# Inverse root mean squares of x: on five columns and spread by products, or on all partitions at once

### What is the reference?

```python
def rmsnorm(x, g):
    xf = x.astype(jnp.float32)
    y = xf * lax.rsqrt(jnp.mean(xf * xf, axis=-1, keepdims=True) + RMS_EPS)
    return (y * g.astype(jnp.float32)).astype(x.dtype)

h = rmsnorm(x, g_pre)
qa, ka, va, fa, za, qb, kb, vb, zb, ga, gb = jnp.split(h @ w_in, cuts, axis=-1)
logf = jax.nn.log_sigmoid(fa.astype(jnp.float32) + b_f.astype(jnp.float32))
o_a, o_b, state = attend(qa, ka, va, logf, qb, kb, vb, rel_bias)
...
merged = jax.nn.sigmoid(ga) * u_a + jax.nn.sigmoid(gb) * u_b
x = x + rmsnorm(merged @ w_out, g_post)
x = x + jax.nn.sigmoid(x @ w_ple_gate) * rmsnorm(p_i @ w_ple, g_ple)
```

### Which lines change?

One float32 product of a 128x128 matrix of ones with each half of `sq_sum` leaves the sums on all 128 partitions. VectorE scales them, ScalarE takes the square root of the whole 128x514 tile, and VectorE takes the reciprocal and does one refining step; the result is `rs_bc` itself. The per-token column `rs` of the core's own tokens is made from it by one small product in the middle of VA0. ScalarE's root stands in its queue ahead of the copies of "f".

```diff
--- before.py
+++ after.py
@@ -710,20 +710,13 @@
             def mean_squares():
                 pe.wait_ge(S["const"], 16)
                 pe.wait_ge(S["acc"], DC - 1)
-                b = open_turn("ms")
-                for i, c0 in enumerate((0, P, 2 * P, 3 * P, NT - P)):
-                    ins = mm(b[:, i:i + 1], sq_sum[:, c0:c0 + P], ones[:, 0:1], start=True, stop=True)
-                ins.then_inc(S["use"], 1)
-
-            def inverse_roots():
-
-                pe.wait_ge(S["root"], 1)
-                b0, b1 = open_score("rs0"), open_score("rs1")
-                spread(b0[:, 0:P], rs[:, 0:1])
-                spread(b0[:, P:2 * P], rs[:, 1:2]).then_inc(S["score"], 1)
-                spread(b1[:, 0:P], rs[:, 2:3])
-                spread(b1[:, P:2 * P], rs[:, 3:4])
-                mm(b1[:, 2 * P:2 * P + 2], rs[:, 4:5].to_broadcast([P, P]), ident[:, P - 2:P], start=True, stop=True).then_inc(S["score"], 1)
+                for name, (lo, hi) in zip(("rs0", "rs1"), HALVES):
+                    mm(open_score(name)[:, 0:hi - lo], ones, sq_sum[:, lo:hi], start=True, stop=True).then_inc(S["score"], 1)
+
+            def own_roots():
+
+                pe.wait_ge(S["rsbc"], 1)
+                mm(open_turn("ms")[0:OWN, 0:1], rs_bc[0:1, 0:OWN], ones[0:1, 0:1], start=True, stop=True).then_inc(S["use"], 1)
 
             def first_projections():
 
@@ -750,7 +743,7 @@
                         b = open_job(job)
                         for c in range(DC):
                             if job == "VA0b" and c == DC // 2:
-                                inverse_roots()
+                                own_roots()
                             ins = product(b[:, 0:hi - lo], stationary(n0, c), (h_hi[:, c, lo:hi], h_lo[:, c, lo:hi]), c == 0, c == DC - 1)
                         ins.then_inc(S["job"], 1)
                     return
@@ -1049,6 +1042,9 @@
                 af(sq[c % 2][:, :] if c else sq_sum[:, :], xT[:, c, :], ACT.Square).then_inc(S["sq"], 1)
             for n in range(1, FIRST):
                 hi_part(n)
+            af(st_a[:, 3:4], st_a[:, 3:4], ACT.Sqrt)
+            act.wait_ge(S["ms"], 1)
+            af(rs_bc[:, :], sq[0][:, :], ACT.Sqrt).then_inc(S["root"], 1)
 
             def queries(turn, q, qs, n):
                 b = grid(turned(act, turn), n)
@@ -1126,6 +1122,7 @@
                         free(af(fx[:, lo:hi], written(act, job)[0:AH, 0:hi - lo], ACT.Copy), job)
                 elif s in ("QA", "QB", "QZ", "zA"):
                     i = ("QA", "QB", "QZ", "zA").index(s)
+                    moved(act, "ms")
                     free(af(own_tok[:, i, :], written(act, s)[0:OWN, :], ACT.Copy, scale=rs_own), s)
                 elif s == "KO":
                     free(af(kvO_tok[:, :], written(act, s)[0:OWN, :], ACT.Copy, scale=rs_own), s)
@@ -1209,22 +1206,6 @@
                 dve.wait_ge(S["hi"], n + 1)
                 V.tensor_tensor(lo_of(n)[:, :], raw(n)[:, :], hi_of(n)[:, :].bitcast(F32), ALU.subtract).then_inc(S["lo_v"], 1)
 
-            def first_guess(v, y, t):
-
-                link(V.tensor_scalar(t.bitcast(I32), v.bitcast(I32), 1, None, ALU.logical_shift_right))
-                link(V.tensor_scalar(y.bitcast(I32), t.bitcast(I32), -1, 0x5F3759DF, ALU.mult, ALU.add))
-
-            def inverse_root(v, y, t, done):
-
-                first_guess(v, y, t)
-                for i in range(3):
-                    link(V.scalar_tensor_tensor(t, v, -0.5, y, ALU.mult, ALU.mult))
-                    link(V.tensor_tensor(t, t, y, ALU.mult))
-                    last = V.scalar_tensor_tensor(y, t, 1.5, y, ALU.add, ALU.mult)
-                    if i < 2:
-                        link(last)
-                last.then_inc(done, 1)
-
             V.memset(kv_past[:, 0, 0:GRP // 2 + P], 1.0).then_inc(S["blank"], 1)
             V.memset(neg_max[:, :, :], 0.0)
             V.memset(den[:, :, :], 0.0)
@@ -1259,19 +1240,24 @@
 
             def roots():
 
-                b = turned(dve, "ms")
-                used(V.tensor_scalar(ms[:, :], b[:, 0:KB + 1], 1.0 / D, EPS, ALU.mult, ALU.add), "ms")
-                moved(dve, "ms")
+                v, y, t = sq[0][:, :], rs_bc[:, :], sq[1][:, :]
+                for i, (lo, hi) in enumerate(HALVES):
+                    b = scored(dve, f"rs{i}")
+                    V.tensor_scalar(v[:, lo:hi], b[:, 0:hi - lo], 1.0 / D, EPS, ALU.mult, ALU.add).then_inc(s_scf[i], 1)
+                for i in range(2):
+                    dve.wait_ge(s_scf[i], 1)
                 link(V.memset(st_a[:, 0:1], 0.0))
                 V.memset(st_a[:, 1:2], 0.0).then_inc(S["ms"], 1)
-                inverse_root(ms[:, :], rs[:, :], rt[:, :], S["root"])
+                dve.wait_ge(S["root"], 1)
+                link(V.reciprocal(y, y))
+                link(V.scalar_tensor_tensor(t, v, -0.5, y, ALU.mult, ALU.mult))
+                link(V.tensor_tensor(t, t, y, ALU.mult))
+                V.scalar_tensor_tensor(y, t, 1.5, y, ALU.add, ALU.mult).then_inc(S["rsbc"], 1)
+                dve.wait_ge(S["rsbc"], 1)
 
             def roots_out():
-                for i, (lo, hi) in enumerate(((0, 2 * P), (2 * P, NT))):
-                    b = scored(dve, f"rs{i}")
-                    V.tensor_copy(rs_bc[:, lo:hi], b[:, 0:hi - lo]).then_inc(s_scf[i], 1)
-                for i in range(2):
-                    dve.wait_ge(s_scf[i], 1)
+
+                used(V.tensor_copy(rs[0:OWN, 0:1], turned(dve, "ms")[0:OWN, 0:1]), "ms")
 
             def forget():
                 dve.wait_ge(S["small"], 48)
@@ -1496,10 +1482,12 @@
                 if s == "ms":
                     roots()
                 elif s == "rs":
-                    roots_out()
                     narrow_out("KA0")
                     forget()
                     page_rows()
+                elif s == "VA0":
+                    narrow_out(s)
+                    roots_out()
                 elif s in NARROW and s != "KA0":
                     narrow_out(s)
                     if s == "VA3":
```

### What does the profiler show before the change?

One profiled execution on the slowest core, in us unless ns is written; L12 is line 12 of the kernel. 1 busy time (PEld: TensorE's weight loads), 2 busy tenths in 40 slices (PEclk: granted clock), 3 DMA queues, 4 the chain that ended last, 5 costly groups with the idle time before them and its releaser, 6 DMA issues.

```text
span 235.1 us, 3735 instructions; the slowest of 8 cores (231.1 to 235.1 us)
## 1 busy us (share of the span) xinstructions
PE 222.6 (95%) x1400; PEld 170.6 (73%) x1400; DVE 167.8 (71%) x297; ACT 128.4 (55%) x193; POOL 49.1 (21%) x68
## 2 busy tenths in 40 slices
PE   7599999989999999989999999998899999999994
PEld 6388966964799698769969988985566265565673
DVE  1495797997963742675463978766997459999895
ACT  3685458805703824372453338629388249698371
POOL 2030338405760014838600000000000003000000
PEclk9769999997999999999999999999997999999999
DMA  4998658946987893799998999993845998991001
GB/s 90 275 287 284 195 166 247 276 167 163 325 268 203 198 343 93 228 299 257 189 152 252 330 270 341 321 332 100 328 162 117 323 343 235 270 347 32 3 0 46
DMA packets 17846, 52.06 MB, mean 221 GB/s; under 512 B 4905, under 2 KB 5165, under 8 KB 17684
## 3 DMA queue, kind: packets, MB, share of 16 engines
q1 hardware_dynamic: 14836, 43.12, 60.3%
q0 software_dynamic: 2704, 8.67, 14.8%
q10 hardware_dynamic: 288, 0.04, 0.1%
HBM read 50.82 MB, written 3.35 MB: 230 GB/s over the span
## 4 chain that ended last, share of the span: by engine, by line
PE 70%; DVE 19%; ACT 4%; issue 3%; DMA 3%; SPq 0%; DVEq 0%; ACTq 0%
PE pj L663 55%; DVE w_lo L1210 8%; DMA w_raw<-in_w 3%; ACT w_hi L1030 2%; PE tr L1011 2%; PE tr L903 2%; PE sc L861 2%; PE tr L838 1%; PE tr L850 1%; DVE probT L1360 1%; PE tr L884 1%; ACT merged L1086 1%; PE sc L874 1%; DVE prob L1353 1%; PE pj L687 1%
## 5 line engine op out<-in xcount | busy, mean ns | idle before, releaser
L1210 DVE TENSOR_TENSOR w_lo<-w_raw,w_hi 128x1024 fp32r<-128x1024 f32 x75 | 92.1, 1254 | 24.9 <-ACT w_hi L1030 24.6
L1030 ACT ACTIVATE w_hi<-w_raw 128x1024 fp32r<-128x1024 f32 x75 | 76.5, 1050 | 29.0 <-PE pj L663 23.4
L663 PE MATMUL pj<-h_hi,w_hi 128*128 128x258 f32 (+2 forms) x224 | 65.8, 294 | 1.8 <-DVE w_lo L1240 1.8
L663 PE MATMUL pj<-h_hi,w_lo 128*128 128x258 f32 (+2 forms) x224 | 63.9, 285 | 0.0
L663 PE MATMUL pj<-h_lo,w_hi 128*128 128x258 f32 (+2 forms) x224 | 63.6, 284 | 0.0
L663 PEld LDWEIGHTS pj<-h_hi,w_hi 128*128 128x128 f32 x224 | 43.3, 193 | 3.5 <-DVE w_lo L1240 2.1
L663 PEld LDWEIGHTS pj<-h_lo,w_hi 128*128 128x128 f32 x224 | 43.5, 194 | 0.5 <-issue 0.5
L663 PEld LDWEIGHTS pj<-h_hi,w_lo 128*128 128x128 f32 x224 | 43.3, 193 | 0.0
L663 PE MATMUL pj<-w_hi,h_hi 128*66 128x512 f32 x72 | 29.5, 409 | 0.2 <-DVE w_lo L1210 0.2
L663 PE MATMUL pj<-w_hi,h_lo 128*66 128x512 f32 x72 | 28.8, 401 | 0.0
L663 PE MATMUL pj<-w_lo,h_hi 128*66 128x512 f32 x72 | 28.8, 399 | 0.0
(11 more groups left out here) (304 smaller groups left out, 329.2 us busy)
## 6 DMA issues: line engine op xcount, KB each, us to landing
w_raw<-in_w SPq DMA_DIRECT2D x75, 512.0 KB, 7.3
xT<-in_xT SPq DMA_DIRECT2D x8, 257.0 KB, 7.9
out_buf<-in_buf POOLq DMA_DIRECT2D x6, 256.0 KB, 6.9
curve<-curve_dram POOLq DMA_DIRECT2D x6, 128.0 KB, 6.4
out_buf<-in_buf POOLq DMA_DIRECT2D x3, 254.0 KB, 6.1
toep<-gen_dram POOLq DMA_DIRECT2D x4, 176.0 KB, 10.8
w_raw<-in_w SPq DMA_DIRECT2D x2, 256.0 KB, 7.5
kv_buf<-in_buf POOLq DMA_DIRECT2D x2, 256.0 KB, 5.1
```

The lines of the kernel that those rows point to most:

```text
L663: ins = mm(out, lhs[a], rhs[b], start=first and i == 0, stop=last and i == 2)
L1030: af(hi_of(n)[:, :], raw(n)[:, :], ACT.Copy).then_inc(S["hi"], 1)
L1210: V.tensor_tensor(lo_of(n)[:, :], raw(n)[:, :], hi_of(n)[:, :].bitcast(F32), ALU.subtract).then_inc(S["lo_v"], 1)
```

### How long did it take before?

| | us |
|---|---|
| time, median of 3 runs | 237.2 (236.61 to 237.25) |
| time of the profiled execution | 236.91 |
| its span, slowest core (core 6) | 235.1 |
| spans of the 8 cores | 231.1 to 235.1 |
| TensorE matmul busy | 222.6 (95%) |
| VectorE busy | 167.8 (71%) |
| ScalarE busy | 128.4 (55%) |

### Did it help?

Run time went up by 1.8%.

| | before | changed |
|---|---|---|
| time, median | 237.19 us (236.12 to 240.19, 10 runs) | 240.88 us (240.13 to 242.87, 9 runs) |
| ratio, 95% interval | | 1.0178 [1.015, 1.0205] |
| the profiled execution, its slowest core's span | 236.91 us, 235.1 us | 241.71 us, 239.9 us (core 7) |
| from the mean-square products to the first A scores, least and most of the 8 cores | 28.38 to 28.41 us | 31.95 to 31.98 us on seven, 32.32 on one |

The change makes the kernel slower by 3.7 us, or 1.78% (1.5% to 2.05%). The busy times hardly tell it: the page of the changed kernel, part 1, has VectorE busier by 2.0 us and ScalarE by 3.3 us, and TensorE busy for about as long as before.

What follows compares the result with a forecast made beforehand. The prediction took TensorE and VectorE in turn to set the order up to 52 us. VectorE's chain coming 4.5 us late, with little made up, gave 237.2 + 4.5 = 241.7 us, range 238.3 to 243.4.

Steps and rivals of the forecast that it cites:

- VectorE sets the pace up to the A scores: Low parts, KA0's outputs and forget chain on VectorE come some 4.5 us late, with little made up afterwards.
- The reciprocal costs about 4 us: VectorE's reciprocal over 514 columns: 0.7 us if nothing is paid per column, 6.9 us at 12 ns each; about 4 taken.
- the estimate of 4.2 us: VectorE's reciprocal priced by the skill's repeat count of 8: 8 x 0.53 = 4.2 us, and 242 us in all.
- The sum, 4.5 us: Lateness of VectorE's low parts, KA0's outputs and forget chain, added to 237.2 us to give 241.7 us.
- VA0's bank comes free only behind ScalarE's root: TensorE gets VA0's bank at about 26.1 us, then in the middle of VA0 waits over 1 us more for the roots.
- The 1 us of TensorE: Removing the spreading products saves TensorE 1.05 us, which is lost again in its wait for the roots.
- The table reload before the exponential: ScalarE's root costs a table reload of 1.28 us before the exponential, mostly hidden behind the late low parts.
- With a reciprocal of 0.7 us: The same sum with VectorE's reciprocal at 0.7 us gives +1.5 us, 238.7 us in all.

### Why the kernel became slower, and where the forecast held and missed

The main cause is VectorE's reciprocal over 128x514, 3.37 us at the head of a queue on which KA0's outputs, the weight tiles' low parts and the forget chain (the work on "f" that ends at the first A scores) all stand. Two runs show it from both sides. Added alone to the kernel before, with its result unused, it delayed the first A scores by 3.1 us, and the kernel took 1.04% [0.19%, 1.88%] longer. With ScalarE's copies of "f" moved ahead of its root, exchanging the reciprocal for a multiplication of 0.43 us made the first A scores start 2.9 us earlier and brought the time from 1.0242 to 1.0073 times that of the kernel before. It is not the only one: exchanged alone, with ScalarE's order as in the changed kernel, it gave back only 1.8 us up to the A scores, where ScalarE's order is a second limit close behind, and nothing that can be told in the time (1.0178 [1.0078, 1.0278]). The change as a whole delayed the A scores by 3.55 us and the end by 3.7 us.

- *VectorE sets the pace up to the A scores, and what it loses there is carried to the end.* Held: 3.55 us up to the A scores, 3.69 us in the time. The profile of the changed kernel shows it from an unexpected side: in two of its cores TensorE ran at its lower clock in the stretch from 24 to 28 us, and their A scores still came 31.96 us after the mean-square products, as on the cores at full clock. Core 3, TensorE by stretches (granted clock is the third number from the end):

```profile
20.00:24.00 4.00, 2.17 (x15) 1.00 0.68 247
24.00:28.00 4.00, 4.00 (x23) 0.57 0.42 124
28.00:32.00 4.00, 3.94 (x29) 1.00 0.44 131
```

- *The reciprocal costs about 4 us, the middle between nothing per column and 12 ns per column.* This is the term that was mis-sized, by 0.6 us: it measured 3.37 us. The middle of the two bounds, 0.7 and 6.9 us, is 3.8 us; that it lies near the measured time is luck, as no row pointed to the middle. A one-column reciprocal (154 ns) tells almost nothing of one over 514 columns. Less that 0.15 us, it is 6.3 ns for each column, six times the 1.05 ns of the three operations behind it (0.69 us). The Trainium skill, "VectorE: DVE Perf Modes", under its heading on the fixed hardware budget, names a repeat count of 8; the estimate of 4.2 us made from it was 0.8 us too long, and the measurement decides.
- *The sum, 4.5 us.* Too large by 0.8 us in the time, most of which is the reciprocal's 0.6 us. Measured were 3.55 us up to the A scores and 3.7 us in the time, 240.88 us against 241.7 forecast.
- *VA0's bank comes free only behind ScalarE's root, and TensorE then waits for the roots too.* That bank is the one which the copy of "f" empties, and the copy stands behind the root in ScalarE's queue. Both waits are there, 1.83 us and 0.66 us (over 1 us was forecast, with the longer reciprocal). They cost nothing of their own while the reciprocal stands: with the copies of "f" moved ahead, the wait for the roots grew to 2.76 us and the A scores started no earlier (31.94 us). The 1 us of TensorE that spreading the roots by products had taken was lost in these waits, as forecast.
- *The table reload before the exponential is mostly hidden.* Held while the reciprocal stands: it costs 0.3 us of the loss, of a load of 1.28 us, by pushing the next load behind it. With the reciprocal left out alone, the same stretch of the forget chain, from `fu` to the product of `fd` and `fr`, took 3.96 us against 3.12 us before, so less of it is hidden when VectorE is early. The Trainium skill, "ScalarE activation tables: per-element evaluation and per-set limits", under "What a function is on this engine", puts one load between two functions of different sets at 1283 ns; the trace agrees.
- *With a reciprocal of 0.7 us the loss would be 1.5 us.* By the forecast's own terms it would be 1.2 us, 4.5 less 3.3. With the reciprocal left out alone, 1.75 us stayed up to the A scores (30.15 us): there ScalarE's order, hidden until then, sets the pace, and VectorE waits 0.55 us for its exponential. The time did not come down to 238.7 us, though: 1.0178 [1.0078, 1.0278] was measured. What the forecast had no step for is TensorE's clock, which fell to its lower level in five of eight cores after 2.4 to 2.7 us without work ahead of the A scores. With products of constants in that gap the clock stayed up there on all eight cores and the profiled execution took 238.8 us, but the executions of that kernel reach from there to 246.9 us. So how much of the time the clock had cost is not shown.

What stays open: with the reciprocal left out, the copies ahead and TensorE kept running, the time was 1.0032 [0.999, 1.0074] of before. Whether the reload and the longer chain cost anything by themselves in the end lies within that interval. Up to the A scores the trace gives 0.5 to 0.6 us on the two cores where no weight tile came late, and up to 2.4 us on the others, where ScalarE waited 0.58 to 2.19 us for one. Why the tile comes late was not tested.

### What carries over to other kernels?

Price an operation over the columns it will have, and don't read a wide reciprocal off a one-column row: here, doing on 514 columns of all partitions what was done on five columns traded eleven steps of 0.2 us and a spread of 1 us for four wide steps, one of 3.4 us. When two engines are late at the same place, taking out either cause alone can show nothing in the time (here 1.0178 and 1.0242, against 1.0178 with both in), while both together give it back (1.0073); so take out each, and then both. Read such a case by an interval between two fixed events on every core, which in the kernel before agreed within 0.03 us on all eight, where its whole times differ by more than 1%.

### What did the runs show of the hardware?

- VectorE's reciprocal over 128x514 float32 took 3.37 us, a multiplication by a constant over the same tile 0.43 us, and an operation on two such tiles 0.69 us.
- TensorE's granted clock fell to its lower level (1.2 of 2.4 GHz) after short waits, and not on every core that had the same wait: in the kernel before on one of eight, after 1.18 us ahead of the A scores (1.20 to 1.23 us on the others); in the changed kernel on two of eight cores after 1.83 us, while a core that had waited 2.20 us kept it; with the copies of "f" ahead on seven of eight after 2.1 to 2.8 us, and not on the eighth, after 2.76 us; in the kernel before with a reciprocal added on three of eight after 2.5 us.
- The two A-score products, 1.10 us at the upper level, took 2.04 us on a core that had fallen to the lower one.
